# A hybrid attention and Fourier layer on eight cores: order of the first loads, place of the late queries in the attention loop, gate weights by column, eight x tiles in the end stage

## What was changed

- GpSimd issues its first weight load after x tile 3 has landed; SyncE sends x tiles 0 to 3, then small tables, then x tiles 4 to 7, and x tiles from 8 on after the fourth adaLN block.
- The first four query groups get their reciprocal root by Ln and Exp on ScalarE instead of two instructions on GpSimd.
- Query groups 16 to 31 (blocks 2 and 3), 16 in a row in the slots before, are put one or two behind each gate column, in another order of tiles and heads. Rotation follows three steps after the product (before: two) and turning five (before: three).
- The gate weights of a column pair (1792 KB) become loads of one column (896 KB), in five places with an order of their own.
- The DFT tables of the sine part are loaded after the last Fourier product, and those of the cosine part after the last fold, both ahead of the wait for query group 15.
- In the output projection stage eight x tiles are held instead of four; the scratch store of a tile is issued eight tiles later.

```diff
@@ constants, q_group, plan @@
+MIX_PLACE = (0, 1, 0, 1, 0, 1, 0, 2) + tuple((0, 2, 3)[i % 3] for i in range(12)) + tuple((4, 0, 2, 3)[i % 4] for i in range(12))
 def q_group(i):
-    return 4 * (i // 8) + i % 4, (i % 8) // 4
+    if i < 16:
+        return 4 * (i // 8) + i % 4, (i % 8) // 4
+    return 8 + 4 * ((i % 8) // 4) + i % 4, (i - 16) // 8
+def q_ready(qb, c):
+    if qb < 2:
+        return 8 * qb + (4 if c < 4 else 8)
+    return 16 + 4 * (qb - 1) + (0 if c < 4 else 8)
...
-    longs += [("q", i, 0) for i in range(16, 32)]
-    for tb in range(3):
-        for j in range(8):
-            for part in (0, 2, 3, 1):
-                longs.append(("m%d" % part, tb * 8 + j, (tb + 1) * 8 * UB + UB))
+    nq = 16
+    for L in range(24):
+        for part in (0, 2, 3, 1):
+            longs.append(("m%d" % part, L, (L // 8 + 1) * 8 * UB + UB))
+        for _ in range((2 if L % 3 == 0 else 1) if nq < 28 else 1):
+            if nq < 32:
+                longs.append(("q", nq, 0))
+                nq += 1
...
-                    shorts.append((b + 3, "qt", cur[1]))
+                    shorts.append((b + 5, "qt", cur[1]))
...
-        ready = sorted(s for s in shorts if s[0] <= b)
+        ready = sorted((s for s in shorts if s[0] <= b), key=lambda s: (s[1] != "qt", s))
@@ tiles @@
-    mix_slot = [sb(o, BF16, (28, 256)) for o in (175.5, 189.5)]
-    mix_first = [sb(143.5, BF16, (16, 256)), sb(191.5, BF16, (12, 256))]
-    mix_late = sb(127.5, BF16, (28, 256))
+    mix_slot = [sb(o, BF16, (28, 128)) for o in (191.5, 143.5, 175.5, 127.5, 183.5)]
-    x4 = [sb(95.5 + 4 * i, F32, (1024,)) for i in range(4)]
+    x8 = [sb(o + 4 * i, F32, (1024,)) for o in (95.5, 135.5) for i in range(4)]
+    def mix_turn(L):
+        before = [k for k in range(L) if MIX_PLACE[k] == MIX_PLACE[L]]
+        return len(before), before[-1] if before else None
@@ tensor @@
-            w.wait_ge(s["hrTe"], NKP + 8 * qb + (4 if c < 4 else 8))
+            w.wait_ge(s["hrTe"], NKP + q_ready(qb, c))
...
-                w.wait_ge(*mix_landed(tb * 4 + j // 2))
+                w.wait_ge(r["d_wm"][place_], 16 * mix_turn(i)[0] + 16)
@@ scalar @@
         for i in range(4):
             square_q(i, 3 + i)
+            c0 = 24 + (i % 2) * 16
+            w.wait_ge(s["hred"], NKP + i + 1)
+            h.activation(out=st(c0 + 8, 8), in_=st(c0, 8), func=AF.Ln, bias=eps_col, scale=1.0).then_inc(s["kln"], 1)
+            w.wait_ge(s["kln"], NKP + i + 1)
+            h.activation(out=st(c0 + 8, 8), in_=st(c0 + 8, 8), func=AF.Exp, scale=-0.5).then_inc(s["qrs"], 1)
@@ vector @@
+            if u == 16:
+                w.wait_ge(s["m1"], 6)
...
+            for kind, i, bk in done_before(b, 3):
+                if kind == "q":
+                    q_rotate(i)
             for kind, i, bk in done_before(b):
                 if kind == "q":
                     q_heads(i, bk)
-            for kind, i, bk in done_before(b, 2):
-                if kind == "q":
-                    q_rotate(i)
...
-            if t % 4 == 1 and t > 1:
-                tb = (t - 5) // 4
-                w.wait_ge(s["hTe"], NHTE + t - 1)
+            if t % 4 == 2 and t > 2:
+                tb = (t - 6) // 4
+                w.wait_ge(s["hTe"], NHTE + t - 2)
@@ gpsimd @@
+        def mix_load(L):
+            p = MIX_PLACE[L]
+            turn, last = mix_turn(L)
+            if last is not None:
+                w.wait_ge(s["m1"], last + 1)
+            elif p == 0:
+                w.wait_ge(s["pq"], 8)
+            elif p == 1:
+                w.wait_ge(s["pp"], 8)
+            elif p == 2:
+                w.wait_ge(s["qps"], 24)
+            elif p == 3:
+                w.wait_ge(s["m1"], 8)
+            else:
+                w.wait_ge(s["qps"], 32)
+            load_k(mix_slot[p], wmix_d[L % 8], r["d_wm"][p], 28)
...
+        w.wait_ge(r["d_x"][3], 16)
         for i, (v, hf) in enumerate(ADA_FIRST):
             load_k(ada_slot[i], wada_d[v * 2 + hf], r["d_ada"][i], 8)
...
-        for i in range(4):
-            q_rstd(i)
...
         load_k(Wo, wo_d, s["d_wo"], 8)
-        mix_load(15)
+        for L in range(28, 32):
+            mix_load(L)
@@ sync @@
-        for t in range(2, 8):
+        load_x(2)
+        load_x(3)
+        (gk_bc, gq_bc, cs_t)
+        for t in range(4, 8):
             load_x(t)
-        (gk_bc)
+        w.wait_ge(r["d_ada"][0], 16)
         (tabk)
-        w.wait_ge(r["d_ada"][2], 16)
+        w.wait_ge(r["d_ada"][3], 16)
         for t in range(8, NKT):
             load_x(t)
...
+        for i in (1, 0):
+            if i == 1:
+                w.wait_ge(s["fps"], 16)
+            else:
+                w.wait_ge(s["ff"], 4)
+            for j in range(2):
+                (dft_tab[i][:, j])
         w.wait_ge(s["hw"], NKP + 16)
         load_tabq(3)
-        w.wait_ge(s["fps"], 16)
-        w.wait_ge(s["ff"], 4)
-        for i in (1, 0):
-            for j in range(2):
-                (dft_tab[i][:, j])
         w.wait_ge(s["av"], NSTEP)
         w.wait_ge(s["add"], 8 * NU)
-        for t in range(NT + 4):
-            if t >= 4:
-                w.wait_ge(s["x1"], t - 3)
-                h.dma_start(out=x1_d[(t - 4) * 128:(t - 3) * 128, :], in_=x4[t % 4]).then_inc(r["d_x1"][t % 4], 16)
+        w.wait_ge(s["m1"], 24)
+        for t in range(NT + 8):
+            if t >= 8:
+                w.wait_ge(s["x1"], t - 7)
+                h.dma_start(out=x1_d[(t - 8) * 128:(t - 7) * 128, :], in_=x8[t % 8]).then_inc(r["d_x1"][t % 8], 16)
             if t < NT:
-                if t >= 4:
-                    w.wait_ge(s["xn"], NKT + t - 3)
-                    w.wait_ge(r["d_x1"][t % 4], 16 * (t // 4))
-                h.dma_start(out=x4[t % 4], in_=x_d[t * 128:(t + 1) * 128, :]).then_inc(r["d_x"][t % 4], 16)
+                if t >= 8:
+                    w.wait_ge(s["xn"], NKT + t - 7)
+                    w.wait_ge(r["d_x1"][t % 8], 16 * (t // 8))
+                h.dma_start(out=x8[t % 8], in_=x_d[t * 128:(t + 1) * 128, :]).then_inc(r["d_x"][t % 8], 16)
```

More of the change, by code:

```diff
@@ L41 @@
  d_cond d_ident d_badac d_gcols d_gk d_tabk d_gq d_cs d_alt d_altc d_sel d_gfin d_brow d_dft d_wkv d_wf d_wo d_wd""".split()
-RINGS = dict(d_x=10, d_ada=4, d_wq=2, d_tabq=2, d_wm=3, d_x1=4, d_out=4, d_wgu=2)
+RINGS = dict(d_x=10, d_ada=4, d_wq=2, d_tabq=2, d_wm=5, d_x1=8, d_out=4, d_wgu=2)
 class Port:
@@ L139, in plan @@
             end[s[1:]] = b
-    for i in range(4, 32):
-        t, hf = q_group(i)
-        assert end["qt", i] + 2 < 8 * UB * (t // 4) + 4 * UB * hf - 1, (i, end["qt", i])
+    for i in range(4, 30):
+        assert end["qt", i] < end["q", i + 2] + 3, i
+    for u in range(NU):
+        if q_ready(u // 8, u % 8) > 4:
+            assert max(end["qt", i] for i in range(4, q_ready(u // 8, u % 8))) + 1 < UB * u - 1, u
     for fg in range(4):
@@ L181, in build @@
     wf_d = din("w_f", [128, 4096])
-    wmix_d = din("w_mix", [4, 128, 7168])
+    wmix_d = din("w_mix", [8, 128, 3584])
     wo_d = din("w_o", [128, 8192])
@@ L589, in mix @@
         def mix(part, i, b, half, nparts):
-            tb, j = divmod(i, 8)
+            tb = i // 8
             n = 4 if part == 3 else 8
+            k0 = (0, 8, 16, 24)[part]
+            place_ = MIX_PLACE[i]
             if half == 0:
-                w.wait_ge(*mix_landed(tb * 4 + j // 2))
+                w.wait_ge(r["d_wm"][place_], 16 * mix_turn(i)[0] + 16)
                 if part == 1:
@@ L606, in mix @@
             m = n // nparts
-            ins = group(bank(b), n, lambda k: mix_w(tb, j, part, k), rhs, half * m, half * m + m)
+            ins = group(bank(b), n, lambda k: mix_slot[place_][:, k0 + k, :], rhs, half * m, half * m + m)
             if half == nparts - 1:
@@ L911, in scalar @@
                 w.wait_ge(s["x1"], t + 1)
-                h.activation(out=junke, in_=x4[t % 4], func=AF.Square, scale=1.0 / 32.0,
+                h.activation(out=junke, in_=x8[t % 8], func=AF.Square, scale=1.0 / 32.0,
                              accum_out=st(64 + (t % 4) * 2)).then_inc(s["sq"], 1)
@@ L921, in scalar @@
                     w.wait_ge(s["xT"], NKT + t - 2)
-                h.activation(out=xne[t % 3], in_=x4[t % 4], func=AF.Copy, scale=st(65 + (t % 4) * 2)).then_inc(s["xn"], 1)
+                h.activation(out=xne[t % 3], in_=x8[t % 8], func=AF.Copy, scale=st(65 + (t % 4) * 2)).then_inc(s["xn"], 1)
         for g, (i, tq, b) in enumerate(GU):
@@ L1226, in vector @@
         w.wait_ge(s["mt"], 32)
-        for t in range(NT + 2):
+        for t in range(NT + 3):
             if t < NT:
@@ L1234, in vector @@
                     tt(tmpf[t % 2][:, half], bank((t % 3) * 2 + nb), GTm[:, half], ALU.mult).then_inc(s["eg"], 1)
-                    w.wait_ge(r["d_x"][t % 4], 16 * (t // 4 + 3))
+                    w.wait_ge(r["d_x"][t % 8], 16 * (t // 8 + 3))
                     w.wait_ge(s["eg"], 2 * t + nb + 1)
-                    ins = tt(x4[t % 4][:, half], tmpf[t % 2][:, half], x4[t % 4][:, half], ALU.add)
```

(94 more changed lines are left out.)

## What the kernel has to compute

```python
# D_MODEL 1024, SEQ 2048, CTX_LEN 256, HEAD_DIM 64, 16 query heads, 4 key/value heads, D_FF 2816
sh_m, sc_m, gt_m, sh_f, sc_f, gt_f = adaln(cond_lat, w_ada, b_ada)      # silu(c) @ w_ada + b_ada
h_c = modulate(rms_norm(ctx, g_norm_mix), csh_m, csc_m)
kc, vc = split(h_c @ w_in[:, Q_W:V_END], 2)
kc = rms_norm(to_heads(kc), g_k)
h_x = modulate(rms_norm(x, g_norm_mix), sh_m, sc_m)
qx, kx, vx, fx, glx = split_in_proj(h_x @ w_in)
qx = apply_rope(rms_norm(to_heads(qx), g_q)); kx = apply_rope(rms_norm(to_heads(kx), g_k))
attn = softmax(qx @ [kc, kx].T / 8) @ [vc, vx]
four = real(fft2(fx in 4 channel groups, over positions and channels))
g_attn, g_four = split(sigmoid(glx + b_gate), 2)
mix = (g_attn * (attn @ w_attn_proj) + g_four * (four @ w_fourier_proj)) @ w_o
x = x + gt_m * mix
x = x + gt_f * swiglu(modulate(rms_norm(x, g_norm_ffn), sh_f, sc_f), w_gate_up, w_down)
return rms_norm(x, g_final)
```

## Baseline

| what | us |
|---|---|
| median of 3 runs | 1512.32 |
| lowest, highest | 1511.48, 1653.43 |
| the profiled execution's own time | 1513.74 |
| its span in the profile (slowest core, core 1) | 1512.2 |
| its TensorE busy | 1296.7 |
| its VectorE busy | 837.6 |
| its ScalarE busy | 818.8 |
| its GpSimd busy | 139.7 |
| granted TensorE clock, mean over the cores | 0.953 to 0.955 |

### One profiled run, no edit

One profiled execution on the slowest core, in us unless ns is written; L12 is line 12 of the kernel. 1 busy time (PEld: TensorE's weight loads), 2 busy tenths in 40 slices (PEclk: granted clock), 3 DMA queues, 4 the chain that ended last, 5 costly groups with the idle time before them and its releaser, 6 DMA issues.

```text
span 1512.2 us, 28341 instructions; the slowest of 8 cores (1506.9 to 1512.2 us)
## 1 busy us (share of the span) xinstructions
PE 1296.7 (86%) x10096; PEld 572.8 (38%) x10096; DVE 837.6 (55%) x1270; ACT 818.8 (54%) x1045; POOL 139.7 (9%) x180
## 2 busy tenths in 40 slices
PE   0566788885977799999999999977999999999997
PEld 0454233332322233333333334433444444444443
DVE  0476577785887777777777773554222221114443
ACT  1463777784966699899999982356111111111111
POOL 0001211112033300000000000111000000000000
PEclk9988888997988899999999999999999999999999
DMA  9940333111110043223444249455154251112331
GB/s 164 284 76 29 57 63 55 31 29 63 22 29 1 1 76 73 50 51 64 85 68 82 51 73 186 98 183 178 29 94 73 57 97 30 29 56 99 110 112 70
DMA packets 22064, 116.50 MB, mean 77 GB/s; under 512 B 3341, under 2 KB 3494, under 8 KB 15782
## 3 DMA queue, kind: packets, MB, share of 16 engines
q0 software_dynamic: 6912, 65.54, 24.9%
q1 hardware_dynamic: 15014, 49.14, 9.8%
HBM read 163.42 MB, written 16.78 MB: 119 GB/s over the span
## 4 chain that ended last, share of the span: by engine, by line
PE 64%; DVE 11%; DMA 8%; issue 8%; ACT 5%; POOL 3%; SPq 1%; DVEq 0%; ACTq 0%; POOLq 0%
PE PS L417 38%; PE PS L773 10%; PE PS L497 8%; DVE SB L937 7%; PE PS L513 6%; DMA x_scratch<-SB 4%; ACT SB L896 3%; DMA SB<-x 3%; POOL SB L1277 2%; POOL SB L1275 1%; DVE SB L942 1%; DVE SB L948 1%; ACT SB L791 1%; DVE SB L1004 1%; PE PS L617 1%
## 5 line engine op out<-in xcount | busy, mean ns | idle before, releaser
L417 PE MATMUL PS<-SB 128*128 128x512 bf16 (+1 forms) x3328 | 767.1, 380 | 58.7 <-DVE SB L937 14.1
L896 ACT ACTIVATE SB<-PS 128x1024 bf16<-128x1024 f32 x576 | 558.5, 1038 | 44.6 <-PE PS L497 38.4
L937 DVE TENSOR_TENSOR SB<-SB 128x2048 bf16<-128x2048 bf16 (+7 forms) x531 | 463.7, 886 | 113.4 <-POOL SB L1277 37.2
L417 PEld LDWEIGHTS PS<-SB 128*128 128x128 bf16 x3328 | 309.1, 100 | 462.4 <-issue 175.8
L937 DVE TENSOR_TENSOR SB<-PS,SB 128x512 f32<-128x512 f32 (+3 forms) x262 | 172.1, 674 | 320.1 <-PE PS L417 246.7
L497 PE MATMUL PS<-SB 64*64 64x512 bf16 x2304 | 238.7, 405 | 12.4 <-ACT SB L896 7.1
L927 ACT ACTIVATE SB<-PS 128x512 f32<-128x512 f32 x88 | 52.4, 597 | 241.2 <-PE PS L417 240.1
L513 PE MATMUL PS<-SB 64*64 64x512 bf16 x2304 | 175.8, 390 | 0.6 <-ACT SB L896 0.5
L773 PE MATMUL PS<-SB 128*128 128x512 bf16 x704 | 152.1, 379 | 1.0 <-DVE SB L937 1.0
L497 PEld LDWEIGHTS PS<-SB 64*64 64x64 bf16 x2304 | 72.4, 106 | 148.0 <-issue 125.9
L784 ACT COPY SB<-PS 128x512 bf16<-128x512 bf16 (+2 forms) x94 | 67.2, 723 | 83.7 <-PE PS L481 45.0
(11 more groups left out here) (66 smaller groups left out, 402.1 us busy)
## 6 DMA issues: line engine op xcount, KB each, us to landing
SB<-w_mix POOLq DMA_DIRECT2D x15, 1792.0 KB, 14.5
SB<-x SPq DMA_DIRECT2D x32, 512.0 KB, 17.3
SB<-w_ada POOLq DMA_DIRECT2D x12, 1024.0 KB, 10.2
SB<-w_gu POOLq DMA_DIRECT2D x11, 1024.0 KB, 9.5
x_scratch<-SB SPq DMA_DIRECT2D x16, 512.0 KB, 5.4
SB<-x_scratch SPq DMA_DIRECT2D x16, 512.0 KB, 3.3
out<-SB SPq DMA_DIRECT2D x16, 512.0 KB, 2.6
SB<-w_dn POOLq DMA_DIRECT2D x2, 2048.0 KB, 21.7
```

The costliest lines, as they stand in the source:

```text
L417: ins = h.matmul(out, lhsT=lhs(k), rhs=rhs(k), start=k == 0, stop=k == n - 1 and not more)
L896: h.activation(out=PT(n), in_=bank((n % 2) * 2, 2), func=AF.Exp, scale=1.0).then_inc(s["exp"], 1)
L937: return h.tensor_tensor(out=out, in0=a, in1=b, op=op)
```

## Timing with the edit

The edit saved 3.6% of the run time.

The changed kernel takes 1458.51 us (median, 1457.68 to 1460.22) against 1512.32 us for the kernel before: a ratio of 0.9644 with a 95% interval of 0.9625 to 0.9662, so 53.8 us less. The prediction was 1442 us with 1418 to 1470 as its range.

The account below looks back on a forecast made before the run. The prediction took the kernel as a string of stages with different limits, the change acting where TensorE waits. Savings 12 + 8 + 10 + 28 + 17 less 5 made 70 us, so 1442 us, range 1418 to 1470.

Parts of the forecast that it names:

- Start: Before the first keys: with x first, squares, norms and turning hide under the weight loads, saving 12 of 18 us.
- First four query groups: Root of the first four query groups: two short ScalarE instructions replace GpSimd's pair, saving about 2 us each, 8 in all.
- DFT tables: Loop's DFT table loads: issued some steps before they are needed, removing 8.40 us of the chain, with the restart about 10 us.
- Output projection: Output projection's 16 tiles, 85 us: eight x tiles make TensorE's 66.39 us the pace instead of the store, saving 17 us.
- Gate columns behind the loop: Columns 28 to 31, loaded behind the loop beside Wo and eight x tiles: a cost of 5 us.
- Query groups between the gate columns: Query groups 16 to 31 spread among gate columns: at those columns' TensorE density, 463 us against 491, saving 28 us.
- The rival: Gate columns in the loop: 20 us loads make 24 columns wait 5 us each, giving 1562 us; chance of slower 0.02.

## Afterwards

### Why the prediction held, and which of its terms were off

The main cause of the 53.8 us is the end stage together with the start. Holding eight x tiles instead of four in the output projection is worth 23.6 us: with four put back the kernel took 1482.07 instead of 1458.51 us, with VectorE waiting 30.4 us for x in that stage instead of 2.2, since each later load of a tile then stood behind a store of 4.9 to 5.9 us. Sending x ahead of the adaLN weights is worth 9.6 us: with the old order of loads the kernel took 1468.13 us. Another 8 us ahead of the loop go with the root of the first four query groups on ScalarE, and some 6 us with the earlier loads of the DFT tables; neither of these was taken out alone by a run, they are read from the traces. The loop as a whole gained 19.1 us (745.5 to 726.4; step times here and below are medians over the eight cores).

The forecast was a sum of 70 us, of which 53.8 came. Point by point:

- Start, 12 us forecast. Measured 9.6 us, first keys at 56.3 instead of 67.1 us. The norms and transposes did go under the weight loads, and what is left is the load of the key and value weights, 40.25 us from issue to landing in the chain.
- First four query groups, 8 us forecast. With the loads in their old order the loop still started 8.2 us earlier (148.7 against 156.9 us), and in the chain of waits a group took 3.5 instead of 5.3 us.
- DFT tables, 10 us forecast, 6.1 us between steps 68 and 84 by the traces. The wait of 8.40 us is gone. What is missing goes with query groups 12 to 15, which are rotated and turned in these steps and just ahead of them: with the rotation put back to two steps and the turning to three steps behind the product, steps 68 to 84 took 46.9 us, 9.2 less than before the change, and with the power left out of the root 47.0.
- Output projection, 17 us forecast, 23.6 us measured. This term was too small: TensorE's own 66.39 us, which the forecast took as the floor, was read from a window of 85 us at a granted clock of 0.94. Over the whole stage TensorE was busy 72.28 of 91 us before; with the x tiles in time it was busy 64.26 of 65 us, at a clock of 1.00.
- Gate columns behind the loop, 5 us of cost forecast, 6.4 us measured (58.8 against 52.4 us from the last exponential to the first projection). Column 28 waited for its weights for 12.90 us in the chain, of which TensorE stood 4.2 us.
- Query groups between the gate columns, 28 us forecast, 7.5 us measured for steps 84 to 287 (496.7 to 489.2 us). This is the step that failed. The sum took the density of gate columns without groups, TensorE 96% busy, and laid it on the whole stretch. Where nothing stalled, that held: a column without a group took 15.6 us for its 7 steps, and the five columns from step 162 on with one group each took 21.2 to 21.6 us for 9, so a group cost 5.6 to 6.0 us there; the forecast's figures of 463 us with the 16 groups and 372 without them give 5.7. What the sum put at nothing were stalls. Over all ten columns with one group the mean is 22.7 us, 7.1 us a group, against 112.0/16 = 7.0 in the row before, and eight of the 203 steps took 43.2 us where the others average 2.29: 25 us over, more than the 20.5 that are missing.

These eight steps are of three kinds. The first gate column has no longer any query groups ahead of it that cover its weights' load (13.3 us in two steps): with two groups put ahead of it, steps 84 to 287 took 6.8 us less. Four stand at the ends of units (21.9 us), where the rotation of a group falls right ahead of the read-out of values that TensorE waits for: with the rotation a step earlier the same four took 10.9 us. The two others, steps 97 and 98, stand in the second column, where the first pair of groups is turned (8.0 us; 6.7 with the power left out); the rest of their cause stays open. A group's root on GpSimd makes the last two kinds longer: with the power left out, so that one instruction of 1.07 us was left of 3.7 us, steps 84 to 287 took 6.3 us less. No run moved the read-out of the values ahead of the rotation and left all else in place.

The part of the change that the forecast hardly priced is the later rotation and turning. With them put back to two and three steps and the groups still spread, the kernel took 1480.87 us, 22.4 us more: VectorE waited 18.6 us for GpSimd in steps 84 to 287 instead of 5.5, and steps 0 to 60 lost 7.7 us too. With the groups in a row and the later rotation kept, it took 1475.58 us, 17.1 us more. These two do not add: from step 84 on each without the other was about 7 us slower than the kernel before, both together 7.5 us faster. The earlier gain up to step 68, 5.5 us, goes with the later rotation as well and was not in the sum: with the earlier rotation steps 0 to 68 took 194.4 us, against 187.2 in the changed kernel and 192.7 in the one before.

The measured terms come to 9.6 + 8.2 + 6.1 + 23.6 - 6.4 + 7.5 + 5.5 = 54.1 us, close to the 53.8 of the whole. That the time fell inside the range of 1418 to 1470 us is in part luck: the 6.6 us that the projection gained beyond its term and these 5.5 us were not in the sum, and without them the time would have been about 1471 us.

The rival, in which each column waits 5 us for its weights, did not come: a column's load took 9.0 us from issue to landing against 15.6 us for a column, and in the loop only the first one was waited for, 6.2 us.

### What to carry to other kernels

A sum by density holds for the steps in which nothing stalls and leaves out the few that stall: here eight of 203 steps took back 25 us. So list from the plan the steps in which two duties of an engine's fixed order meet, one of which waits and the other of which is waited for. Spreading a chain of hand-overs helped here only together with the delay that the chain needs, so change and measure the two together as well as alone. When a buffer is refilled only behind a store, count how many tiles the refill lags behind; more tiles turn a pace set by the store into one set by the engine.

### What the runs showed of the hardware

GpSimd's small instructions in a group's root have more than one duration, and it goes by what VectorE had begun just before them. A pair sum of VectorE adds two bf16 tiles of 128x2048 elements in 1.22 us. In the changed kernel, from step 84 on, the addition on 128x8 elements took 0.23 or 0.24 us where no pair sum ran, and 1.06 or 1.07 us where one had begun 0.25 us earlier. The power took 2.61 or 2.62 us where a pair sum had begun 0.14 us earlier, and 1.67 us where a pair sum began 0.3 to 0.8 us after it; that pair sum kept its 1.22 us. From step 84 on this holds for all 40 slow powers and all 88 others of the eight cores. Both kinds on GpSimd, at 488 us and at 564 us (start, length):

```profile
488.24 1.07 POOL L1284 TENSOR_SCALAR SB<-SB 128x8 f32<-128x8 f32 x1 [4.00 <-DVE SB L1011]
489.45 2.61 POOL L1286 TENSOR_TENSOR SB<-SB 128x8 f32<-128x8 f32 x1
563.98 0.24 POOL L1284 TENSOR_SCALAR SB<-SB 128x8 f32<-128x8 f32 x1 [3.01 <-DVE SB L1011]
564.37 1.67 POOL L1286 TENSOR_TENSOR SB<-SB 128x8 f32<-128x8 f32 x1
```

The first two lines are the slow kind: 3.68 us for a root instead of 1.91. In the kernel before, the power never took 2.61 us in the row of late groups (1.67 to 1.89 us), though the addition took 1.68 us for three of them on core 1; the changed order of VectorE puts a pair sum right in front of the power.

The Trainium skill, page "SBUF — State Buffer", section "SBUF: two separate sides", says of the port pair of VectorE and GpSimd: "The shared pair is an exclusive lock, not a bandwidth split", held by the first comer for its whole instruction. For a pair sum that came first the trace agrees: the addition that began 0.25 us behind it ended 0.10 us after it. For a power that came first the measurement differs from the page: the pair sum that began within it took its usual 1.22 us, so it was not blocked for the whole of the power.

The Trainium skill, page "PSUM — Partial Sum Buffer", section "Engine vs sequencer instructions", calls the queues of ScalarE, VectorE and GpSimd strictly first in, first out. The trace agrees: VectorE's 1.09 us of waiting for GpSimd stood ahead of a read-out that needs nothing of GpSimd, and TensorE, which needed that read-out, idled for 3.36 us.
